# Head norm in two parts, with the early heads projected first, and weight units rounded inside the attention heads

### Which function is being tuned?

```python
def _hybrid_mixer(h, w_in, b_f, w_conv, q_g, kv_g, w_uq, w_ukv, head_g, w_o, cos, sin):
    z = h @ w_in
    ...
    o_fox = _block_causal_attention(fq, fk, fv, cum_log_f)            # 6 heads of 64
    o_conv = b_gate * _causal_depthwise_conv(c_gate * h_in, w_conv)   # 256 = 4 heads of 64
    q = (_rms_norm(c_q, q_g) @ w_uq)                                  # 6 heads of 96
    kv = (_rms_norm(c_kv, kv_g) @ w_ukv)                              # 6 heads of 64 + 64
    ...
    o_mla = _block_causal_attention(q, k, v)                          # 6 heads of 64
    o = jnp.concatenate([o_fox, o_conv, o_mla], axis=-1)
    o = _rms_norm(o.reshape(bsz, seq, 16, 64), head_g.reshape(16, 64))
    return o.reshape(bsz, seq, 1024) @ w_o

for layer in range(2):
    ...
    y = _hybrid_mixer(...)
    x = _layer_norm(ALPHA * x + (1.0 + gate1) * y, ln1_g[layer], ln1_b[layer])
    ...   # dense SwiGLU in layer 0, top-2-of-8 expert SwiGLU in layer 1, then a second norm
```

### What was edited?

The 16 heads fall into two parts: part 0 is the six heads of the first attention group and two of the convolution, part 1 the other eight. Part 0 is squared, summed and normalised between the attention groups. Inside the last head of the second group, ahead of its last PV product, TensorE turns the four blocks of part 0. They are scaled and split around the norm of part 1, and the projection begins with units that need them alone; the blocks of part 1 are turned in the middle of the first half of the projection. The projection begins with columns 512 to 1023. The four units of the up-projection are rounded inside heads 0 to 3 of the first group and six units of `w_o` inside the six heads of the second: on ScalarE behind a head's second exponential, on VectorE ahead of the copy of the next head's keys. The loops over heads on ScalarE and VectorE are written out. The layer norm reads its two banks by two instructions of 512 columns where it had one of 1024.

```diff
+        def heads_square(eng, l, part):
+            eng.wait_ge(A["oev"], ATT(l, part) + HEADS)
+            eng.wait_ge(conv_done, l + 1)
+            dst, h0, c0 = (CN, 0, 12) if part == 0 else (OSQ, 6, 14)
+            for i in range(TC):
+                eng.activation(dst[:, i, 0:384], OA[:, i, h0:h0 + 6, :].rearrange("p h d -> p (h d)"), ACT.Square)
+                eng.activation(dst[:, i, 384:512], OA[:, i, c0:c0 + 2, :].rearrange("p h d -> p (h d)"),
+                               ACT.Square).then_inc(osq, 1)
+        def heads_sqrt(eng, l, part):
+            q = 2 * l + part
+            sums = SS[:, 1, :].rearrange("p (i h) -> p i h", h=16)[:, :, 8 * part:8 * part + 8]
+            eng.wait_ge(on_sum, 4 * (q + 1))
+            eng.activation(sums, sums, ACT.Sqrt, bias=CST[:, C_EPS + 1:C_EPS + 2], scale=1.0 / HD).then_inc(on_sqrt, 1)
+        def heads_sum(eng, l, part):
+            q = 2 * l + part
+            src = CN if part == 0 else OSQ
+            for i in range(TC):
+                eng.wait_ge(osq, 4 * q + i + 1)
+                eng.tensor_reduce(SS[:, 1, 16 * i + 8 * part:16 * i + 8 * part + 8],
+                                  src[:, i, 0:512].rearrange("p (h d) -> p h d", d=HD), AX.X, ADD).then_inc(on_sum, 1)
+        def heads_norm(eng, l, part):
...
+            eng.reciprocal(rs, rs).then_inc(on_rd, 1)
+            eng.wait_ge(on_rd, q + 1)
+            for i in range(TC):
+                for h, o, n in ((h0, 0, 6), (c0, 6, 2)):
+                    ins = eng.tensor_tensor(OA[:, i, h:h + n, :], OA[:, i, h:h + n, :],
+                                            SS[:, 1, 16 * i + 8 * part + o:16 * i + 8 * part + o + n].unsqueeze(2)
+                                            .to_broadcast([P, n, HD]), MUL)
+                ins.then_inc(on_done, 1)
...
@@ att_pe, a head @@
                     att_score(eng, hb + 1, 3, 1 - p, K)
+                if last:
+                    close()
                 att_pv(eng, hb, h, 3, p, w)
@@ att_act, a head @@
                 exp(hb, 0, p, w)
                 exp(hb, 1, p, w)
+                between(h)
                 pev(hb, 0, w)
@@ ScalarE @@
-                for j in range(4):
-                    round_unit(act, b + 20 + j, 0, 2 * UP_COLS[j])
-                att_act(act, l, 0)
+                att_act(act, l, 0, lambda h: round_unit(act, b + 20 + h, 0, 2 * UP_COLS[h]) if h < 4 else None)
+                heads_square(act, l, 0)
+                heads_sqrt(act, l, 0)
...
-                for n in range(24, 30):
-                    round_unit(act, b + n, 0)
-                att_act(act, l, 1)
...
+                att_act(act, l, 1, lambda h: round_unit(act, b + 24 + h, 0))
+                def scale_heads(ks):
+                    for k in ks:
+                        te_scale(act, TE["o", l] + k, 0, k % 4, T, VCOL[:, 8 + 8 * l + k:8 + 8 * l + k + 1])
+                scale_heads(range(2))
+                heads_square(act, l, 1)
+                scale_heads(range(2, 4))
+                heads_sqrt(act, l, 1)
+                scale_heads(range(4, 8))
@@ VectorE @@
+                att_dve(dv, l, 0, lambda h: rest_unit(dv, b + 20 + h, 0, 2 * UP_COLS[h]) if h < 4 else None)
+                heads_sum(dv, l, 0)
+                heads_norm(dv, l, 0)
...
+                att_dve(dv, l, 1, lambda h: rest_unit(dv, b + 24 + h, 0))
+                split_heads(range(2))
+                heads_sum(dv, l, 1)
+                split_heads(range(2, 4))
+                heads_norm(dv, l, 1)
+                split_heads(range(4, 8))
@@ TensorE @@
-                att_pe(pe, l, 1)
+                def close():
+                    pe.wait_ge(on_done, 8 * l + 4)
+                    pe.wait_ge(A["exp"], 4 * (ATT(l, 1) + HEADS))
+                    heads_turn(range(4))
+                att_pe(pe, l, 1, close)
                 pe.wait_ge(A["oev"], ATT(l, 1) + HEADS)
-                pe.wait_ge(on_done, 4 * (l + 1))
-                for k in range(DC):
-                    te_transposes(pe, TE["o", l] + k, k, ...)
-                pe.wait_ge(te_l, TE["o", l] + 8)
                 for u in range(4):
                     n = b + 24 + u
+                    if u == 2:
+                        pe.wait_ge(on_done, 8 * l + 8)
+                        pe.wait_ge(te_a, TE["o", l] + 4)
+                        heads_turn(range(4, 8))
+                    pe.wait_ge(te_l, TE["o", l] + 2 * u + 2)
                     pe.wait_ge(split, n + 1)
```

More of the change, by code:

```diff
@@ L35 @@
 WIDTHS = [P, 224, 256, 320, 384, 448, 512]
-O_CHUNKS = [slice(0, 2), slice(2, 6, 3), slice(6, 8), slice(3, 5)]
-O_ORDER = [0, 1, 2, 5, 6, 7, 3, 4]
+O_PAIR = [0, 1, 2, 6, 7, 3, 4, 5]
 def program(nc, a, out, ybuf):
@@ L440, in program @@
         A = {s: sem("att_" + s) for s in ("staged", "tq", "tk", "qev", "kev", "score", "mask", "max", "exp", "tp", "pev", "pv", "rd", "oev")}
+        def heads_square(eng, l, part):
[19 more added lines that the diff above has]
+        def heads_norm(eng, l, part):
+            q = 2 * l + part
+            h0, c0 = (0, 12) if part == 0 else (6, 14)
+            rs = SS[:, 1, :].rearrange("p (i h) -> p i h", h=16)[:, :, 8 * part:8 * part + 8]
+            eng.wait_ge(on_sqrt, q + 1)
+            eng.reciprocal(rs, rs).then_inc(on_rd, 1)
[6 more added lines that the diff above has]
+                ins.then_inc(on_done, 1)
         osq, on_sum, on_sqrt, on_rd, on_done = (sem("on_" + s) for s in ("sq", "sum", "sqrt", "rd", "done"))
@@ L499, in att_pv, with att_pe @@
             ins.then_inc(A["pv"], 1)
-        def att_pe(eng, l, g):
+        def att_pe(eng, l, g, close=lambda: None):
             K, b = (HD + 2, KQ_MLA)[g], ATT(l, g)
@@ L539, in att_pe, with att_act @@
             head(b + 5, 5, 1, last=True)
-        def att_act(eng, l, g):
+        def att_act(eng, l, g, between=lambda h: None):
             K, b = (HD + 2, KQ_MLA)[g], ATT(l, g)
@@ L561, in pev, with head @@
                 eng.copy(PTS[i % 2][:, 0:n], PS[:, 4 + i % 2, 0:n]).then_inc(A["pev"], 1)
-            def head(hb, p, last=False, first=False):
+            def head(hb, h, p, last=False, first=False):
                 w = not (first and b == 0)
@@ L576, in att_act, with att_dve @@
             qev(b, 0)
[L577 to L583, removed]
+            for h in range(HEADS):
+                head(b + h, h, h % 2, last=h == HEADS - 1, first=h == 0)
+        def att_dve(eng, l, g, between=lambda h: None):
             K, b = (HD + 2, KQ_MLA)[g], ATT(l, g)
@@ L603, in take @@
                 o = PS[:, 7, p * 256:(p + 1) * 256].rearrange("p (i d) -> p i d", d=HD)
-                eng.tensor_tensor(OA[:, :, ds(h + HEADS * g, 1), :], o, RD[:, p, :].unsqueeze(2).to_broadcast([P, TC, HD]),
+                eng.tensor_tensor(OA[:, :, h + HEADS * g:h + HEADS * g + 1, :], o, RD[:, p, :].unsqueeze(2).to_broadcast([P, TC, HD]),
                                   MUL).then_inc(A["oev"], 1)
@@ L649, in gated @@
                     eng.wait_ge(ln_bn, 5 * (m - 2) + 2)
-                eng.tensor_tensor(LT[i % 2][:, :].rearrange("p (a b) -> p a b", a=2), src(i),
-                                  GB[:, n % 2, :].rearrange("p (a b) -> p a b", a=2), MUL).then_inc(ln_bn, 1)
+                for at, part in src(i):
+                    ins = eng.tensor_tensor(LT[i % 2][:, at], part, GB[:, n % 2, at], MUL)
+                ins.then_inc(ln_bn, 1)
             gated(0)
@@ L1346, in _ @@
                     load(sp, b + 20 + j, 0, w[l, :, :, o:o + UP_COLS[j]], 2, UP_COLS[j])
-                for half in range(2):
+                for half in (1, 0):
                     for u in range(4):
-                        if l == 0 and half == 1 and u == 2:
+                        if l == 0 and half == 0 and u == 2:
                             sp.wait_ge(zero_done, 1)
@@ L1355, in _ @@
                                              ).then_inc(y_st, 16)
-                        load(sp, b + 24 + 4 * half + u, 0, w_o[l, :, O_CHUNKS[u], half * 512:(half + 1) * 512], 2, 512)
+                        load(sp, b + 28 - 4 * half + u, 0, w_o[l, :, 2 * u:2 * u + 2, half * 512:(half + 1) * 512], 2, 512)
                 if l == 0:
@@ L1565, in _ @@
                         ins.then_inc(up_out, 1)
-                for n in range(24, 30):
-                    round_unit(act, b + n, 0)
-                att_act(act, l, 1)
[L1570 to L1576, removed]
-                for k in range(DC):
-                    g = VCOL[:, 8 + 8 * l + O_ORDER[k]:8 + 8 * l + O_ORDER[k] + 1]
-                    te_scale(act, TE["o", l] + k, 0, k, T, g)
+                att_act(act, l, 1, lambda h: round_unit(act, b + 24 + h, 0))
[7 more added lines that the diff above has]
+                scale_heads(range(4, 8))
                 for n in range(30, 32):
@@ L1663, in _ @@
                     norm_cols(dv, 1)
-                    ln_dve(dv, 1, lambda i: PS[:, 2 * i:2 * i + 2, :], lambda i: dv.wait_ge(sem("ffn_t"), i + 1))
```

(37 more changed lines are left out.)

### What did one profiled run look like?

How to read it: one execution, slowest core, us unless ns; L and a number is a source line. 1 busy time by engine, 2 the same in 40 slices (tenths; PEclk the granted TensorE clock), 3 DMA queues, 4 the chain that set the end, 5 groups by cost and what they waited for, 6 DMA issues and landing times. The chain is left out here.

```text
span 2763.0 us, 34460 instructions
## 1 busy us (share of the span) xinstructions
PE 2391.8 (87%) x12126; PEld 2040.2 (74%) x12127; DVE 1671.4 (60%) x1859; ACT 1202.5 (44%) x1614; POOL 283.6 (10%) x290
## 2 busy tenths in 40 slices
PE   4978789999959787749999979977999996999991
PEld 4766568888857675638787879977989895878781
DVE  6654557644375446549898945543333344989894
ACT  2235422222132245227787744432222223778782
POOL 1131028500002300010000000000000000000004
PEclk9989899999989898969999989988999998999996
DMA  8646015433126301149999966652333333999992
GB/s 330 219 138 242 16 61 170 147 94 92 61 93 239 102 29 61 31 157 374 355 377 365 375 210 197 196 164 70 101 105 106 106 99 117 365 355 383 348 378 114
DMA packets 231581, 521.25 MB, mean 189 GB/s; under 512 B 18092, under 2 KB 43794, under 8 KB 231440
## 3 DMA queue, kind: packets, MB, share of 16 engines
q1 hardware_dynamic: 211248, 448.47, 46.9%
q0 software_dynamic: 19648, 69.00, 7.2%
q10 hardware_dynamic: 544, 2.10, 0.2%
HBM read 488.05 MB, written 29.36 MB: 187 GB/s over the span
## 5 line engine op out<-in xcount | busy, mean ns | idle before, releaser
L193 DVE TENSOR_TENSOR WL<-RAW,WH 128x1024 fp32r<-128x1024 f32 (+1 forms) x802 | 995.7, 1262 | 514.1 <-ACT WH L187 481.8
L187 ACT CAST WH<-RAW 128x1024 fp32r<-128x1024 f32 (+1 forms) x802 | 828.4, 1051 | 800.1 <-PE PS L1049 272.0
L1049 PE MATMUL PS<-HTH,WH 128*128 128x224 f32 (+1 forms) x896 | 290.7, 324 | 14.5 <-DVE HTL L226 6.3
L1049 PE MATMUL PS<-HTH,WL 128*128 128x224 f32 (+1 forms) x896 | 289.6, 323 | 0.0
L1049 PE MATMUL PS<-HTL,WH 128*128 128x224 f32 (+1 forms) x896 | 289.3, 323 | 0.0
L889 PE MATMUL PS<-WH,HTH 128*128 128x512 f32 x672 | 268.0, 399 | 18.4 <-PEq L295 11.5
L889 PE MATMUL PS<-WH,HTL 128*128 128x512 f32 x672 | 263.8, 393 | 0.0
L889 PE MATMUL PS<-WL,HTH 128*128 128x512 f32 x672 | 263.2, 392 | 0.0
L1049 PEld LDWEIGHTS PS<-HTH,WH 128*128 128x128 f32 x896 | 172.4, 192 | 24.7 <-issue 17.4
L1049 PEld LDWEIGHTS PS<-HTL,WH 128*128 128x128 f32 x896 | 172.4, 192 | 7.4
L1049 PEld LDWEIGHTS PS<-HTH,WL 128*128 128x128 f32 x896 | 172.5, 192 | 7.2
(11 more groups left out here) (273 smaller groups left out, 4206.0 us busy)
## 6 DMA issues: line engine op xcount, KB each, us to landing
RAW<-in_exp_w_gate SPq DMA_DIRECT2D x224, 512.0 KB, 5.2
RAW<-in_exp_w_up SPq DMA_DIRECT2D x224, 512.0 KB, 5.2
RAW<-in_exp_w_down SPq DMA_DIRECT2D x224, 512.0 KB, 5.0
MODW<-in_w_mod POOLq DMA_DIRECT2D x80, 512.0 KB, 5.7
RAW<-in_w_in SPq DMA_DIRECT2D x32, 512.0 KB, 6.8
expert_rows<-ZERO SPq DMA_DIRECT2D x4, 4096.0 KB, 28.1
RAW<-in_ffn_w_gate SPq DMA_DIRECT2D x22, 512.0 KB, 3.9
RAW<-in_ffn_w_up SPq DMA_DIRECT2D x22, 512.0 KB, 3.8
```

Of the source, the lines that this page charges most:

```text
L187: eng.copy(WH[s][:, 0:n], RAW[s][:, 0:n]).then_inc(rounded, 1)
L193: eng.tensor_tensor(WL[s][:, 0:n], RAW[s][:, 0:n], WH[s][:, 0:n].bitcast(fp32), SUB).then_inc(split, 1)
L1049: ins = eng.matmul(o, wt[s][:, f:f + P], xt[:, k, 0:N], start=(k == 0 and j == 0 and (not small or fc % 2 == 0)), stop=(k == DC - 1 and j ...
```

### How long did it take before?

| what | value |
|---|---|
| time, median of three runs | 2768.61 us |
| the profiled execution's own time, and its span | 2764.88 us, 2763.0 us |
| busy share of TensorE, VectorE, ScalarE | 87%, 60%, 44% |
| mean granted TensorE clock | 0.933 |
| layer 0, 270 to 313 us (second attention group): TensorE busy, clock | 40.26 of 43 us, 0.96 |
| layer 0, 313 to 326 us (head norm): TensorE busy, clock | 0.83 of 13 us, 0.55 |
| layer 0, 326 to 345 us (turns, first matmuls of `w_o`): TensorE busy, clock | 13.53 of 19 us, 0.77 |
| four squares (ScalarE), four sums, four multiplications (VectorE), 128x1024 each | 3.89, 4.60, 4.63 us |
| scale (ScalarE), rounding and rest (VectorE) of one turned block of 128x512 | 0.69, 0.42 and 0.69 us |

### What happened to the run time?

The edit saved 1.5% of the run time.

The changed kernel takes 2724.69 us (median of four runs, 2719.32 to 2728.42); the kernel before takes 2767.27 us beside it. The ratio is 0.9848 with a 95% interval of 0.9831 to 0.9866: 42 us less. The profiled executions have spans of 2763.0 and 2722.7 us.

The account below looks back on a forecast made before the run. No engine is saturated; TensorE waits for a chain through ScalarE and VectorE. Saving 15 us (norm) and 4.5 (scores), less 1 to 1.5 (heads), makes about 18 per layer, 36 for two: 2733 us, 2723 to 2746 in 8 of 10.

Parts of the forecast that it names:

- the cost of rounding inside a head: Inside heads: the 1.23 us rest slightly overfills VectorE's 1.17 us wait ahead of the key copy, costing 1 to 1.5 us per layer.
- TensorE no longer waits for the head norm: Last head's output to the projection's second half: 46.7 us becomes about 30, saving 17 less 2 for clock, 15 per layer.
- the first scores of the second group no longer wait for six roundings: Second group's start: the key copy waits for six rests; without the rounding, scores start 4.5 us earlier.
- The clock term: Around the output projection: a slow clock at two short stops takes 2 us per layer off the saving.
- The delay of the last head: Second group's last head: turning part 0 delays it by about 2.3 us, half of 5.03 less a short wait.
- The split read of the layer norm: Layer norm: reading it by split instructions costs some tenths of a us.
- the rest of the program would only shift: Outside the mixers: the feed-forward parts only shift, with no gain or loss of their own.
- The way to the other side: All 24 heads: late rounds and rests lose 1.7 us or more each, 41 us, giving about 2775 us; slower had 0.03.

### Why was the prediction right, and where its terms were off?

The prediction was 2733 us, 2723 to 2746, faster with 0.95. The time is 2724.7 us: faster, near the low end of the range. The order of the causes was right. One step (the cost of rounding inside a head) failed, one wait was put down to the wrong engine, and two terms were mis-sized. Layer by layer it was less close than the total: the prediction gave each layer 18 us, and in the profiled execution layer 1 gained 22.4 us. Layer 0 gained 17.5 us, because a slow first head, which no term foresaw, took 4.8 us back. Without it the profiled execution would have taken about 2720 us (an estimate: its 2724.5 us less the 4.8), below the range; so that the time lies inside it is in part luck.

**Main cause: TensorE no longer waits for the head norm.** Before, 22.4 us passed in each layer between the start of the last head's output and the first matmul of the output projection, and 47.1 to 47.2 us up to its second half. Now it is 2.65 us and 28.3 to 29.8 us. The prediction counted 17 us per layer here, with a later last head taken in, and took off 2 us for the clock. Measured, it is 17.5 and 16.8 us in layers 0 and 1, clock and the second attention group's heads taken in. Most of it comes from multiplying the early half of the heads while the late half (part 1) is normalised: with the projection held back until the second part of the heads was normalised, turned and split, and all else of the change in place, the kernel took 2740.3 us, and the stretch up to the second half was 40 us long, 11 longer than in the changed kernel and 7 shorter than before.

**Second cause: the first scores of the second group no longer wait for six roundings.** The step was that the first scores come 4.5 us earlier per layer; it was 4.5 and 4.9 us (8.01 us from the first turn of queries to the first scores, then 3.49 and 3.15). With the roundings put back ahead of the groups the changed kernel took 2733.5 us, 8.9 us more. The sum was right and the wait only in part: the prediction had the copy of the keys wait for VectorE's six rests, and that was the smaller share, 1.2 us in layer 0. Ahead of it TensorE had stood 4.15 us, now 0.67, for the copy of the queries, which came behind ScalarE's six roundings. By these rows, taking away the rests alone would have left that wait.

**The step that failed: what a rounding costs inside a head.** The prediction said that a rest of 1.23 us overfills VectorE's wait of 1.17 us and costs 1 to 1.5 us per layer. It fits: the key copy starts 0.03 us behind the rest, when TensorE has just delivered. The rest starts 0.35 us behind the start of the 0.42 us instruction ahead of it, so the two overlap by 0.07 us, and the room was 1.24 us where the idle time in the trace says 1.17. And the heads became shorter, 7.13 us instead of 7.24, for a reason that the prediction passed over: the change writes out the loops over heads. With the loops written out alone the heads also came every 7.13 us, and with the roundings taken out of the heads again the changed kernel kept 7.13 us. So rounding inside a head cost nothing, and instead of losing 1 to 1.5 us per layer the heads won about 0.7 us by the written-out loops (0.11 us at three distances in each of two groups).

**The clock term was too large.** The prediction took off 2 us per layer for matmuls at the slow clock behind two short stops. In layer 0 the granted clock stayed at 1.00 (2.4 GHz) from 320 to 346 us, behind an idle time of 2.9 us, and nothing was lost. In layer 1, behind an idle time of the same length, it was 0.94 over the same stretch (0.72 in the first 6 us, part of them at 1.2 GHz, and 1.00 from there on), and that stretch took 1.5 us longer. So the term measured 0 and 1.5 us. Before the change, behind an idle time of 12.2 us, the turns and one more idle time of 5.5 us (5.3 in layer 1), the clock was 0.88 and 0.87 in the first half of the projection. What made the two layers differ was not tried.

**The delay of the last head was 1.4 us and not 2.3.** The last head's output now comes 5.76 us behind the one before it, and it came after 4.33 us. The turn of four blocks took 1.92 us at full clock, where the prediction halved 5.03 us of a turn at the slow clock. The split read of the layer norm, put at some tenths, made each read 0.06 us longer (1.29 us for two instructions, 1.23 for one).

**That the rest of the program would only shift held as a sum, and was no matter of course.** All that is outside the two mixers took 2378.3 us before and 2377.9 after. That they agree so well is in part chance: the three stretches outside the mixers changed by +3.2, -4.9 and +1.3 us, and two executions of one and the same kernel differed there by as much. With the roundings moved into the heads and the loops written out, and nothing else, the mixers were 12.8 us shorter and the kernel still took 2765.5 us, as long as before (ratio 0.9993, 0.9984 to 1.0003). In its traces VectorE stopped for about 8 us instead of 2 to 3 at two changes of expert. With 42 idle memsets added to VectorE's program ahead of the experts the stops were back at 2.1 and 2.8 us and the time at 2762.0 us; the other 6 us of the 12.3 that its mixers gained are not explained. The changed kernel issues as many VectorE instructions ahead of its experts as the one with the memsets, and stops for 2.3 and 2.8 us; the kernel before stopped for 2.9 and 2.2 us. So the measured 42 us hold no gain from these stops, but with its code placed otherwise the changed kernel could have lost some us of them, and a forecast from the mixer's rows could not see that.

The way to the other side that the prediction named, 1.7 us lost per head by late roundings, did not occur in any run.

### What carries over to other kernels?

Where an engine waits for a reduction over several independent pieces, let it start on the pieces that were ready long ago, and put the reduction of the late ones beside that work: here it brought 11 us per layer, and the shorter reduction together with the early turn only 7. Follow a chain of waits to its first link before naming what it waits for: here the longest wait was one link ahead of the one that the rows showed. Idle time that another engine's answer ends is room for work of about its own length, also inside a tight loop, if the work stands directly behind the last instruction ahead of the wait. When a local gain that a trace shows is missing from the total, compare the "issue" waits of every engine at far-off branches before doubting the gain.

### What did the runs show of the hardware?

- A change in the length of VectorE's program moved stops far behind it: 7.7 and 8.0 us against 2.1 and 2.8 us at two changes of expert, with the same work. The profile calls them "issue", waiting for nothing that it shows. Four and three 8 KB loads of a queue that the profile names "instruction" begin within the long stops and one within each short one, and at both places, in eight traces, VectorE's next instruction starts 1.9 to 2.0 us behind the start of such a load. That speaks for the loading of instructions; the profile does not say for which engine a load is.
- With the place of the output given by a register, VectorE started that instruction about 0.11 us later (0.31 against 0.20 us from the reciprocal to the output). In the kernel before, the last head, which stands outside the loop and has a fixed place, also had 0.20 us.
- GpSimd's copy of keys for the second head took 1.50 us while VectorE was busy with rests, and 0.51 us in the changed kernel, where VectorE was idle. Timelines of the kernel before and after, layer 0:

```profile
259.71 1.50 POOL L456 COPY SK<-KA 128x384 f32<-128x384 f32 x1
```

```profile
267.42 0.51 POOL L493 COPY SK<-KA 128x384 f32<-128x384 f32 x1
```

  By the Trainium skill, page "SBUF — State Buffer", section "Who interferes with whom", a VectorE instruction with two inputs in SBUF contends with a GpSimd instruction that reads SBUF. Each of those rests reads RAW and WH, and the traces agree: the copy took 1.50 us in both layers of all three kernels that take six rests there, and 0.51 us in the others. Nobody waited for that copy.
- The load of ScalarE's tables took 1.28 us in every case. From the end of the instruction ahead of it to the start of the one behind it a switch took 1.3 us where the next one was ready (layer 1 of the changed kernel, 1067.79 to 1069.11 us). The Trainium skill, page "ScalarE: Activation LUTs", section "What ACT_TABLE_LOAD costs", puts the load at about 1283 ns, and the traces agree; it adds about 1380 ns of draining, 2.66 us for a switch, which these traces do not show, and the measurement decides. The change adds a switch to the square root and back between the groups, and the load of the exponential's table at 268.76 us lies in ScalarE's wait for the first scores.
- In the profiled execution of the changed kernel TensorE's clock stood at 0.50 from 193 to 214 us, and the first head of layer 0 was slow: the first group took 50.94 us instead of 46.14 in layer 1. The traces with the roundings ahead (50.97) and the second one with the roundings inside alone (50.91) have it too, the kernel before and the other ones do not. What decides on it was not tried.
